# A hybrid mixer and expert layer: weight copies in thirds of small pieces, scatters one per slot, combine weights last

### What is the reference?

```python
def reference(x, p, ...):                       # x: (2, 8192, 1024) float32
    x = layer_norm(x, ln_in_g, ln_in_b)
    h = x @ w_in + b_in                         # 1024 -> 2560
    a_val, a_gate, b_gate, c_gate, v = split(h) # 512 columns each
    a = causal_depthwise_conv(a_val * sigmoid(a_gate), w31) + b
    a = silu(layer_norm(a))
    s = b_gate * (causal_depthwise_conv(c_gate * v, w3) + b)
    x = LN1(alpha * x + concat(a, s) @ w_out + b_out)
    # experts: the best of 4 groups, then the best 2 of its 4 experts
    hidden = silu(x @ w_gate[e]) * (x @ w_up[e]) * combine[:, e]     # 1024 -> 256
    r = alpha * x + sum over e of hidden @ w_down[e]                 # 256 -> 1024
    return LN2(r + sigmoid(r @ w_pg + b_pg) * (p @ w_pp))
```

### What was edited?

The bf16 copies now cover experts 2 to 15, each in three pieces of 2048 columns, spread over slots 0 to 7 of the second to fourth tile, and each piece is written as two halves of 1024 columns per row; every expert has a semaphore of its own. GpSimd queues the pieces ahead of the slot's powers, and one scatter of x with its two of combine weights in each of slots 0 to 3 in place of all twelve in slot 0. The combine weights of a choice are computed in `choose_w`, behind the addresses. Statistics and normalization of the next tile's x move two slots later, its loads from slot 5 to 7. Behind the mixer SyncE waits for the scatters of x alone, loads the overflow row and three rows of x, and only then waits for the combine weights; the loads of experts 3 and 4 and the flag's store go behind the first five rows, and p's load waits for the second expert.

```diff
...
 CAP = 128
 NSLOT = 24 * 128 + NOV
 ARENA = 205216
-COPIED = tuple(range(4, 16))
+COPIED = tuple(range(2, 16))
 C_PW, C_T1, C_T2, CT_N = 0, 4, 76, 148
 
 PP_BIN = 0
...
         s = {}
         names = "pe act dve pool f_pe f_act f_dve f_pool f_ld ld_xh ld_wo ld_pps ld_con ld_row ld_tab ld_dw st_flag " \
                 "st_zero ld_ovx ld_wpg ld_wpp ld_g2 st_acc ld_pt".split()
-        for stem, n in (("cp", 4), ("ld_w", 8), ("ld_xs", 4), ("ld_r", 4), ("st_x1", 4), ("rg", 2), ("sc_x", 4), ("sc_a", 4),
+        for stem, n in (("cp", 16), ("ld_w", 8), ("ld_xs", 4), ("ld_r", 4), ("st_x1", 4), ("rg", 2), ("sc_x", 4), ("sc_a", 4),
                         ("sc_b", 4), ("ld_gu", 5), ("ld_wd", 8), ("lc_gu", 5), ("lc_wd", 8), ("ld_cb", 3), ("ld_xr", 4), ("st_y", 4), ("ld_x1r", 3),
                         ("ld_yr", 10), ("st_out", 3)):
             names += ["%s%d" % (stem, i) for i in range(n)]
...
                         hicast(tt - 1, sl - 2)
                     if cur:
                         side(tt, sl)
-                    if cur and tt < 3 and 1 <= sl <= 4:
-                        xcast(tt + 1, sl - 1)
+                    if cur and tt < 3 and 3 <= sl <= 6:
+                        xcast(tt + 1, sl - 3)
                     if prv and sl == 3:
                         split(tt - 1, 0)
                     if prv and sl == 4:
...
                 done(v.tensor_scalar(ovf[:], rk[:], CAP - 0.5, None, ALU.is_gt, ALU.bypass))
                 done(v.tensor_copy(ovb[:], ovf[:]), ("ovb", tt))
                 done(v.tensor_tensor(b1_[:], b1_[:], c3(rk), ALU.add))
+
+            def choose_w(tt):
+
                 v.wait_ge(s["act"], at("act", ("tg", tt)))
                 done(v.tensor_scalar(eqg[:], dg[:], -1.0, 1.0, ALU.mult, ALU.add))
                 done(v.reciprocal(eqg[:], eqg[:]))
...
                 done(v.tensor_tensor(cmb[:], cmb[:], eq2[:], ALU.add))
                 done(v.tensor_tensor(comb[:, tt * 4:tt * 4 + 4, :].rearrange("p j (g e) -> p j g e", g=4),
                                      ohg[:].unsqueeze(3).to_broadcast([128, 4, 4, 4]),
-                                     cmb[:].unsqueeze(2).to_broadcast([128, 4, 4, 4]), ALU.mult))
+                                     cmb[:].unsqueeze(2).to_broadcast([128, 4, 4, 4]), ALU.mult), ("cwv", tt))
 
             def choose_c(tt):
 
...
             v.bn_stats(sth[0:32, 0, :], xth[:, 0:512])
             done(v.bn_stats(sth[0:32, 1, :], xth[:, 512:1024]))
             v.bn_aggr(mv_in[0:32, 16, :], sth[0:32, :, :]).then_inc(s["dve"], up("dve", "mvh"))
+            v.wait_ge(s["ld_pps"], at("ld_pps", 0))
+            v.tensor_copy(idb[:], idf[:]).then_inc(s["dve"], up("dve", "idb"))
             for j in range(4):
                 xstat(0, j)
-            v.wait_ge(s["ld_pps"], at("ld_pps", 0))
-            v.tensor_copy(idb[:], idf[:]).then_inc(s["dve"], up("dve", "idb"))
             v.memset(neg2[:], -1.0)
             v.memset(br2[:], 0.0)
             v.memset(ones_b[:], 1.0)
...
                             taps(sl)
                     if prv and sl < 4:
                         resid(tt - 1, sl)
-                    if cur and sl < 4 and tt < 3:
-                        xstat(tt + 1, sl)
+                    if cur and 2 <= sl <= 5 and tt < 3:
+                        xstat(tt + 1, sl - 2)
                     if tt == 0 and sl == 7:
                         v.wait_ge(s["ld_tab"], at("ld_tab", 0))
                         v.wait_ge(s["ld_con"], at("ld_con", 0))
...
                         short(tt, sl - 4)
                     if prv and sl == 7:
                         choose_b(tt - 1)
-            choose_c(3)
+                        if tt == 4:
+                            choose_c(3)
+                        choose_w(tt - 1)
             done(v.tensor_copy(fsb[:], fsum[:]), "fsum")
             v.wait_ge(s["pe"], at("pe", "flag"))
             done(v.tensor_reduce(ftot[:], b_rk[:, 136:140], AX.X, ALU.add))
...
                 if tt:
                     q.wait_ge(s["sc_a%d" % j], at("sc_a%d" % j, tt - 1))
                     q.wait_ge(s["sc_b%d" % j], at("sc_b%d" % j, tt - 1))
+                q.wait_ge(s["dve"], at("dve", ("cwv", tt)))
                 q.indirect_dma_start(out=cw_dram[:, :],
                                      out_offset=bass.IndirectOffsetOnAxis(ap=dst_i[:, g, 1:2], axis=0),
                                      in_=cwv[:, g, 0:1], in_offset=None).then_inc(
...
             for tt in range(5):
                 cur, prv = tt < 4, tt >= 1
                 for sl in range(8):
+                    weights_in(q, tt, sl)
                     if prv and sl < 4:
                         g = (tt - 1) * 4 + sl
                         q.wait_ge(s["dve"], at("dve", ("mv1", g)))
                         power(("rs1", g), mv1[:, g, 1:2], rs1[:, g:g + 1])
-                    if cur and tt < 3 and sl < 4:
-                        rsx(tt + 1, sl)
+                    if cur and tt < 3 and 2 <= sl <= 5:
+                        rsx(tt + 1, sl - 2)
                     if cur and sl == 6:
                         q.wait_ge(s["dve"], at("dve", ("mvy", tt)))
                         power(("rsy", tt), mvy[:, :, 1], rsy[:], 4)
                         shift(("nby", tt), mvy[:, :, 0], rsy[:], nby[:], 4)
-                    if tt >= 2 and sl == 0:
-                        for j in range(4):
-                            scatter(tt - 2, j)
-                        for j in range(4):
-                            scatter_w(tt - 2, j)
-                    weights_in(q, tt, sl)
+                    if tt >= 2 and sl < 4:
+                        scatter(tt - 2, sl)
+                        scatter_w(tt - 2, sl)
             for j in range(4):
                 scatter(3, j)
             for j in range(4):
...
                             s["st_zero"], up("st_zero", 0, 16))
                         sp.dma_start(out=xs_dram[3072:3104, :], in_=zero_b[0:32, :]).then_inc(
                             s["st_zero"], up("st_zero", 0, 16))
-                    if tt < 2 and sl == 5:
+                    if tt < 2 and sl == 7:
                         for j in range(4):
                             sp.wait_ge(s["act"], at("act", ("xcb", tt + 1, j)))
                             xs_load(tt + 2, j)
...
                                 sp.wait_ge(s["dve"], at("dve", "rows2"))
                             sp.dma_start(out=R[:, j, :], in_=rows_of(xs, tt * 4 + j, HALO)).then_inc(
                                 s["ld_r%d" % j], up("ld_r%d" % j, tt, 16))
-            for n in range(5):
+            for n in range(3):
                 if n in COPIED:
                     load_gu(sp, n)
                     load_wd(sp, n)
-            sp.wait_ge(s["dve"], at("dve", "fint"))
-            sp.dma_start(out=flags_dram[0:1, 0:1], in_=fint[0:1, 0:1]).then_inc(s["st_flag"], up("st_flag", 0, 16))
 
 
         X0, XR0, HID0, CB0, SG20, UT0, YO0, ACC0, WPG0, WPP0, GB20, PT0 = (
...
             eng.wait_ge(s["pe"], at("pe", ("gu", n - 5, 3) if n >= 5 else ("p", 3, 7, 2)))
             src = (w_e if n not in COPIED else we_dram)[ORD[n]]
             if n in COPIED:
-                eng.wait_ge(s["cp%d" % (n % 4)], at("cp%d" % (n % 4), n))
+                eng.wait_ge(s["cp%d" % n], at("cp%d" % n, n))
             for u in range(2):
                 eng.dma_start(out=wgu[:, n % 5, u, :, :].rearrange("p c d -> p (c d)"),
                               in_=src[:, u * 2048:(u + 1) * 2048]).then_inc(
...
 
         def weights_in(q, tt, sl):
 
-            k = (tt * 8 + sl - 8) // 2
-            if tt >= 1 and sl % 2 == 0 and k < len(COPIED):
-                n = COPIED[k]
-                q.dma_start(out=we_dram[ORD[n]], in_=w_e[ORD[n]]).then_inc(
-                    s["cp%d" % (n % 4)], up("cp%d" % (n % 4), n, 16))
-            n = {(4, 0): 0, (4, 4): 1, (4, 5): 2}.get((tt, sl))
-            if n is not None and n not in COPIED:
-                load_gu(q, n)
-                load_wd(q, n)
+            for k in range(3 * len(COPIED)):
+                if tt * 8 + sl != 8 + k * 24 // (3 * len(COPIED)):
+                    continue
+                n, c0 = COPIED[k // 3], k % 3 * 2048
+                q.dma_start(out=we_dram[ORD[n]][:, c0:c0 + 2048].rearrange("p (a b) -> a p b", a=2),
+                            in_=w_e[ORD[n]][:, c0:c0 + 2048].rearrange("p (a b) -> a p b", a=2)).then_inc(
+                    s["cp%d" % n], up("cp%d" % n, n, 16))
+            if (tt, sl) == (4, 0):
+                for n in range(3):
+                    if n not in COPIED:
+                        load_gu(q, n)
+                        load_wd(q, n)
 
         def pool_m(q):
             for k in range(4):
...
                 if n not in COPIED:
                     load_gu(q, n)
                     load_wd(q, n)
+            q.wait_ge(s["pe"], at("pe", ("gu", 1, 3)))
             for g in range(4):
                 q.dma_start(out=pt[:, g * 4:g * 4 + 4, :],
```

(12 more changed lines are left out.)

### What did one profiled run look like?

How to read it: one execution, slowest core, us unless ns; L and a number is a source line. 1 busy time by engine, 2 the same in 40 slices (tenths; PEclk the granted TensorE clock), 3 DMA queues, 4 the chain that set the end, 5 groups by cost and what they waited for, 6 DMA issues and landing times.

```text
span 912.5 us, 13135 instructions; the slowest of 8 cores (889.4 to 912.5 us)
## 1 busy us (share of the span) xinstructions
PE 622.8 (68%) x3969; PEld 327.9 (36%) x3969; DVE 479.0 (52%) x952; ACT 302.9 (33%) x422; POOL 188.7 (21%) x271
## 2 busy tenths in 40 slices
PE   0527779968888498982881300589894899399890
PEld 0214443534435154451430300355441454144340
DVE  2527666855687256771676430143231233258998
ACT  1501253332515125140311300233231222369883
POOL 2205302300073000700026133000000000316423
PEclk9877989978898669986795555599986899699996
DMA  8792795799058860589505937586797972835733
GB/s 170 116 180 62 193 302 136 124 157 235 14 105 104 171 148 7 104 107 188 128 36 103 221 103 122 128 248 207 190 277 172 258 282 120 312 130 170 261 125 138
DMA packets 49681, 144.95 MB, mean 159 GB/s; under 512 B 14958, under 2 KB 17534, under 8 KB 48774
## 3 DMA queue, kind: packets, MB, share of 16 engines
q1 hardware_dynamic: 40342, 95.26, 33.6%
q0 software_dynamic: 9264, 48.78, 32.7%
HBM read 137.98 MB, written 58.96 MB: 216 GB/s over the span
## 4 chain that ended last, share of the span: by engine, by line
PE 30%; DMA 29%; DVE 17%; issue 9%; POOL 5%; ACT 4%; SPq 4%; DVEq 1%; ACTq 0%; POOLq 0%
DMA arena<-arena 11%; PE pb L1139 6%; DMA arena<-xs 6%; PE pb L1160 5%; PE pb L350 5%; DMA arena<-xslot_spill 5%; DMA arena<-cw_spill 4%; PE pb L1529 3%; PE pb L394 2%; SPq L993 2%; PE pb L373 2%; POOL cw_spill L925 2%; POOL cw_spill L921 2%; DVE arena L1620 1%; PE pb L1115 1%
## 5 line engine op out<-in xcount | busy, mean ns | idle before, releaser
L350 PE MATMUL pb<-arena 128*128 128x512 bf16 x640 | 164.6, 417 | 18.4 <-DVE arena L674 3.8
L350 PEld LDWEIGHTS pb<-arena 128*128 128x128 bf16 x640 | 65.2, 105 | 105.8 <-issue 49.9
L1139 PE MATMUL pb<-arena 128*128 128x416 bf16 x512 | 96.2, 348 | 0.0
L373 PE MATMUL pb<-arena 128*128 128x128 bf16 x576 | 50.5, 242 | 54.8 <-DMA arena<-arena 33.9
L1226 DVE TENSOR_TENSOR arena<-pb,arena 128x416 f32<-128x416 f32 x32 | 18.9, 591 | 103.2 <-DMA arena<-cw_spill 49.6
L1160 PE MATMUL pb<-arena 128*128 128x512 bf16 (+1 forms) x256 | 65.7, 413 | 6.8 <-DVE arena L1204 6.8
L1139 PEld LDWEIGHTS pb<-arena 128*128 128x128 bf16 x512 | 50.8, 100 | 44.0 <-issue 5.8
L394 PE MATMUL pb<-arena 128*128 128x512 bf16 x256 | 62.2, 386 | 4.5 <-issue 2.4
L1529 PE MATMUL pb<-arena 128*128 128x512 bf16 x256 | 61.8, 385 | 0.0
L373 PEld LDWEIGHTS pb<-arena 128*128 128x128 bf16 x576 | 38.5, 109 | 62.2 <-issue 57.7
L510 ACT ACTIVATE arena<-pb,pps 128x512 f32<-128x512 f32 x32 | 22.0, 687 | 82.9 <-PE pb L350 56.7
(11 more groups left out here) (237 smaller groups left out, 1096.8 us busy)
## 6 DMA issues: line engine op xcount, KB each, us to landing
we_spill<-w_e POOLq DMA_DIRECT2D x12, 1536.0 KB, 20.5
arena<-we_spill SPq DMA_DIRECT2D x36, 512.0 KB, 12.6
arena<-xs SPq DMA_DIRECT2D x32, 512.0 KB, 14.8
y_spill<-arena SPq DMA_DIRECT2D x24, 512.0 KB, 8.8
x_spill<-arena SPq DMA_DIRECT2D x16, 512.0 KB, 25.6
arena<-x_spill SPq DMA_DIRECT2D x16, 512.0 KB, 6.0
out<-arena SPq DMA_DIRECT2D x16, 512.0 KB, 2.9
xslot_spill<-arena SPq DMA_DIRECT2D x1, 6144.0 KB, 29.3
```

The lines of the kernel that those rows point to most:

```text
L350: i_ = pe.matmul(b[:, :], slab[sl][:, dc, k * 128:(k + 1) * 128], xnT[:, dc, :], start=dc == 0, stop=dc == 7)
L373: pe.matmul(o, G[:, blk, j:j + 128], Tm[:, blk, j, :], start=j == 0, stop=False)
L1139: i_ = pe.matmul(banks[k][:, 0:WN], wgu[:, n % 5, u, dc, fc * 128:(fc + 1) * 128], xT[:, gi % 2, dc, cols], start=dc == 0, stop=dc == 7)
```

### What were the times without the change?

| | us |
|---|---|
| time, median of 3 runs (lowest to highest) | 916.49 (911.21 to 927.63) |
| the profiled execution's own time | 914.03 |
| its span, core 4, the slowest (cores: 889.4 to 912.5) | 912.5 |
| TensorE busy in the span | 622.8 |
| first tile, 30 to 135 us: TensorE busy | 66.24 of 105 |
| 176 to 204 us: TensorE busy | 19.51 of 28 |
| VectorE's combine weights, last choice | 529.1 to 533.0 |
| last `dst_i` written | 535.8 |
| experts, 581 to 765 us: TensorE busy in 581 to 643, 643 to 711, 711 to 765 | 56.93 of 62, 51.46 of 68, 49.94 of 54 |
| last stage, 789 to 912 us: TensorE busy | 94.20 of 123 |

### What happened to the run time?

The kernel now needs 10.9% more time.

| | before | after |
|---|---|---|
| time, median, us | 915.64 (4 runs) | 1015.28 (4 runs, 1012.09 to 1034.24) |
| ratio to before, 95% interval | | 1.109, 1.104 to 1.115 |
| profiled span, slowest core, us | 912.5 | 1011.6 |
| to the second tile's first transpose | 125.3 | 108.9 |
| from there to the last router matmul | 392.2 | 528.3 |

The change made the kernel 11% slower. All of the loss lies in the second to fifth passes of the mixer, 136 us longer, and part of it was given back before and behind them. (The lower rows are measured between the first or last matmuls of the stages in the two traces.) The ratio leaves out executions in the chip's slower state, such as those of 1034.24 us after and 927.63 us before.

A forecast was written before the change was run, and what follows sets the result against it. The prediction held that TensorE bounds the mixer only where transfers let it, with DMA engines 95 and 96% busy in two stretches. It summed 916.5 - 25 - 18 - 6 + 6 = 873.5, said 872 us, range 848 to 904.

The forecast's parts named there:

- the broken runs as a benefit: Mixer: copies in three pieces broken at 1024 columns no longer put huge packets beside the shuffles into G; 25 us gained.
- The other side: Mixer: 42 many-packet pieces stall GpSimd or saturate DMA; every tile loses 10 us, about 930 us; slower by over 2%: 0.07.
- the term of 25 us: Mixer: of about 43 us TensorE idleness in three stretches, 25 us gained after extra experts and shorter packets take some back.
- The first tile was to gain 6 us: First tile: DVE no longer waits for x in slot 0; 6 us gained.
- Behind the mixer 18 us: Behind the mixer: combine weights leave the road to dst_i, x rows load earlier with less engine sharing; 18 us gained.
- The experts were to lose 6 us: Expert stage: experts 3 and 4 loaded behind the rows, and p held to the second expert, burden it; 6 us lost.

### Why was the prediction wrong?

I predicted 872 us, in a range of 848 to 904, and the kernel took 1015.28 us, 11% above before. Main cause: each weight piece is one DMA whose pattern has the two halves of a row outermost. The data of a piece then moved about two packets at a time, as they would on two of the 16 DMA engines, and GpSimd, which issues the pieces, stood meanwhile. With the two outer levels of that pattern swapped (and the two blocks of a piece taken from places apart) the kernel took 876.4 us, a ratio to before of 0.949, and GpSimd's idle time in front of the copies fell from 252.5 to 2.1 us.

**The step that failed: the broken runs as a benefit.** The prediction said that pieces broken at 1024 columns would let the shuffles through, the small DMAs that fill the convolution's input `G`, for a gain of 25 us, and that shorter packets would cost a little of that. It read the break as a matter of packet length and not of which level of the pattern is outermost. The runs of 2 KB are innocent: the same runs as 84 plain DMAs took 859.91 us. With two entries outermost, a piece of 512 KB sent its 256 data packets together with 1,792 extra ones of 4 bytes. At 173 ns a data packet, 128 on one engine make 22 us, where 16 on each of 16 would make 2.8 us; this is an estimate from the packets' durations. The trace does not name the engine of a packet, but its times show how many ran at once: at most eight 2 KB packets for 97% of the time with any in the slow kernel, nine or more for 68% with the outer levels swapped. GpSimd's eight longest waits were 20.9 to 32.3 us each, and in two of them the DMA share was 0.40 and 0.46. The Trainium skill, page "DMA: Bandwidth & Descriptors", section "Rules for kernel authors", has this as a rule: an outermost dimension of fewer than 16 entries confines a DMA to at most that many engines, so put one with a multiple of 16 outermost. The trace agrees: shortly before one piece was issued the 2 KB packets still under way ran two at a time for 89% of 5 us, 1,792 is 14 x 128, and the swap removed exactly those packets.

**How it reached TensorE.** GpSimd does its list in order, and the inverse deviations of the norms stand in it behind the copies. In one stretch it stood 26 us in front of a piece, ScalarE waited 28.4 us for the convolution's norm, and TensorE 27.1 us for the next transposes. The scatters of rows go through the same queue, and ScalarE's casts into the buffer `hib`, from which they are scattered, waited 183.8 us for those of the tile before. Not all of that is the pattern's: these waits were nothing in the kernel before, 81.0 us with the outer levels swapped and 33.5 us with whole copies. So 42 pieces went out at one per 11.1 us, and the mixer behind the first tile took 528.3 us for 392.2.

**The other side was named and underpriced.** The prediction's strongest counter-case had GpSimd standing at a full queue, powers and scatters late, and 930 us. That is the road the loss took, but 10 us per tile was assumed, and the 136 us over four passes are 34 each. Whether GpSimd stands for the slow data or for room that the 1,792 extra packets take is open, as both went with the swap.

**The shuffles would have gained little from cutting.** The prediction took a shuffle of 41.18 us in the chain for the wait. That is its time to landing; TensorE waited for shuffles three times in the kernel before, 16.4 us at the longest. The waits of the kernel before, and of the one with whole copies and the rest of the change:

```profile
PE pb L373 <- DMA arena<-arena: 33.9, 3, 16.4
PE pb L373 <- DMA arena<-arena: 40.5, 4, 19.4
```

With unbroken thirds this wait was 37.4 us, with the halves as 84 plain DMAs 29.1 and with the outer levels swapped 25.4. So the finer copies did take up to 15 us from it, but the kernels hardly gained: with whole copies, thirds, halves and swapped levels the ratios were 0.949, 0.952, 0.934 and 0.949, and the mixer behind the first tile took 374.9 us with whole copies and 372.7 with the halves. So the term of 25 us was too large even without the pattern. The same stretch did become 17.3 us shorter with whole copies (392.2 to 374.9 us). With the moves of x's statistics, normalization and loads undone it took 383.6 us, so these have about half of that in these single traces; the runs do not say what gives the rest.

**The other terms had the right sign.** They are read from the kernel with whole copies, which took 873.21 us. The first tile was to gain 6 us and gained 11.3 (125.3 to 114.0); with x's moves undone it was back at 126.6. Behind the mixer 18 us were forecast and 14.2 measured (66.7 to 52.5). The experts were to lose 6 us and lost 3.8 (193.1 to 196.9). In the changed kernel itself the first two gained 16.4 and 20.3 us, and the experts lost nothing (191.8 us). That the kernel with whole copies lands near the forecast of 872 is partly chance, since the shuffle term got its size by another road.

### What carries over to other kernels?

Before a DMA is cut or rearranged, write its pattern out level by level and look at the outermost count; let it be the 128 rows, and make a second DMA rather than a short outer loop. In the profile, hold the packets of each queue against its megabytes: here ten times the packets for the same bytes, at a DMA share that halved where GpSimd stood, were the sign of this fault. On a GpSimd list that also computes for the critical path, the cost of a slow copy is not the transfer but all that stands behind its issue.

### What did the runs show of the hardware?

- A software DMA with an outermost count of two carried 1,792 packets of 4 bytes beside its 256 of data. They took 7 ns each (median), so that their own time is small: all 77,296 packets of 4 bytes in the queue took 628 us of engine time, or 39 us on each of 16 engines, in a span of 1011.6 us.
- The data of such a DMA moved about two packets at a time, and three of them, issued from 234.16 to 238.25 us, about six. GpSimd issued its next one 0.7 to 1.2 us after the queue's last data packet had ended, in six of the eight longest waits.
- Small data packets cost little here. Copies in packets of 32 KB (4.5 us each, median) and in packets of 2 KB (173 ns each) gave 873.21 and 859.91 us, ratios of 0.949 and 0.934; between those two kernels the number of DMAs, 14 and 84, changed too.
- Time from issue to landing was no sign of trouble: 10.8 us median for a piece in the slow kernel and 25.4 us in the one with rows outermost, where GpSimd does not stand and pieces queue one behind another. In the slow kernel 10.8 us is not the time to the last byte: of the pieces issued from 234.16 to 238.25 us, 2 KB packets still ran at 264 us. The three pieces of an expert count up one semaphore, and the landing of one can be told too early from it.
